# Updates of x ahead of the norms, and the FFN's first three tiles and a mixer's first tile chunk by chunk

### What does this kernel compute?

```python
def _rmsnorm(x, g):
    xf = x.astype(jnp.float32)
    y = xf * lax.rsqrt(jnp.mean(xf * xf, axis=-1, keepdims=True) + EPS)
    return (y * g.astype(jnp.float32)).astype(x.dtype)

def _layer(x, mod, h0, ...):
    shift1, scale1, gate1, shift2, scale2, gate2 = [mod[:, i][:, None, :] for i in range(N_MOD)]
    h = _rmsnorm(x, norm_mix) * (1 + scale1) + shift1
    u = h @ w_in
    xa, ya, xb, xc = jnp.split(u, [D_A, 2 * D_A, 2 * D_A + D_B], axis=-1)
    xa = _dwconv(xa, conv_a_w, conv_a_b, 2, 1)
    ha, h_last = _rg_lru(xa.astype(jnp.float32), h0, lru_wa, lru_ba, lru_wx, lru_bx, lru_lam)
    out_a = (ha * jax.nn.gelu(ya.astype(jnp.float32))).astype(x.dtype)
    out_b = _fourier(xb).astype(x.dtype)
    out_c = _conformer_conv(xc, conv_c_w, conv_c_b, ln_c_g, ln_c_b)
    g_a, g_b, g_c = jnp.split(out_norm, [D_A, D_A + D_B])
    m = jnp.concatenate([_rmsnorm(out_a, g_a), _rmsnorm(out_b, g_b), _rmsnorm(out_c, g_c)], axis=-1)
    x = x + gate1 * (m @ w_out)
    h = _rmsnorm(x, norm_ffn) * (1 + scale2) + shift2
    g_, up = jnp.split(h @ w_gu, 2, axis=-1)
    x = x + gate2 * ((jax.nn.silu(g_) * up) @ w_down)
    return x, h_last
```

### What was edited?

In `tail_pass`, all updates of the three chunks come first in VectorE's program and all squares first in ScalarE's, and the three norms and shifts after them. The FFN's first three tiles are taken chunk by chunk, each chunk with all three tiles, in `ffn_order`; the order of the weight blocks (`plan`) follows it. In a mixer's first tile each chunk's `ya` follows its `xa`, into a bank of the ring "gate"; the next tile's `xa` takes the place that `ya` had between the gates.

```diff
@@ -39,6 +39,7 @@
 _o += 16
 NPV = _o
 
+HEAD = 3
 COLS = {"out1": 3072, "inB": 2048, "dgC": 31 * 128}
 
 
@@ -65,6 +66,17 @@
 
 def ffn_nk(q):
     return 8 if q < 5 else 4
+
+
+def ffn_order(q):
+
+    ts = [q * 8 + tl for tl in range(ffn_nk(q))]
+    if q == 0:
+        return [(t, c) for c in range(3) for t in ts[:HEAD]] + [(t, c) for t in ts[HEAD:] for c in range(3)]
+    return [(t, c) for t in ts for c in range(3)]
+
+
+FFN_ALL = [tc for q in range(6) for tc in ffn_order(q)]
 
 
 def plan():
@@ -103,11 +115,13 @@
             for r in range(2):
                 ev.append((("outC", l, r), flag, True))
         for q in range(6):
-            for tl in range(ffn_nk(q)):
-                t = q * 8 + tl
-                use(("gu", l, t), False)
-                for m in mods_after(l, ("F", t)):
-                    use(("mod",) + m, False)
+            for t, c in ffn_order(q):
+                if c == 0:
+                    ev.append((("gu", l, t), True, False))
+                if c == 2:
+                    ev.append((("gu", l, t), False, False))
+                    for m in mods_after(l, ("F", t)):
+                        use(("mod",) + m, False)
             if q < 5:
                 for r in range(4):
                     use(("down", l, q, r), False)
@@ -496,17 +510,17 @@
                          j == 3 and c == 2).then_inc(*S["cs"].inc(tag, j, c))
 
 
-            def xa(l, n):
+            def xa(l, n, c):
                 b = ("inA", l, n)
-                bv = wblk(b, 16)
-                pe.wait_ge(*landed(b))
-                for c, (t0, W) in enumerate(CH):
-                    if n == 0:
-                        pe.wait_ge(*S["hb"].at(l, 0, c, 15))
-                        if l == 0:
-                            pe.wait_ge(*S["hbv"].at(c, 9))
-                    bk = take("main", ("xa", l, n, c), S["xpad"].at(l, n, c))
-                    dense(bk, W, t0, bv, 0, hb, 16).then_inc(*S["xa"].inc(l, n, c))
+                t0, W = CH[c]
+                if c == 0:
+                    pe.wait_ge(*landed(b))
+                if n == 0:
+                    pe.wait_ge(*S["hb"].at(l, 0, c, 15))
+                    if l == 0:
+                        pe.wait_ge(*S["hbv"].at(c, 9))
+                bk = take("main", ("xa", l, n, c), S["xpad"].at(l, n, c))
+                dense(bk, W, t0, wblk(b, 16), 0, hb, 16).then_inc(*S["xa"].inc(l, n, c))
 
             def gates(l, n, p):
 
@@ -522,7 +536,7 @@
 
             def ya(l, n, c):
                 t0, W = CH[c]
-                bk = take("main", ("ya", l, n, c), S["gel"].at(l, n, c))
+                bk = take("main" if n else "gate", ("ya", l, n, c), S["gel"].at(l, n, c))
                 dense(bk, W, t0, wblk(("inA", l, n), 16), 128, hb, 16).then_inc(*S["ya"].inc(l, n, c))
 
             def y_dft(l, tile, parts):
@@ -576,14 +590,21 @@
                         p_dft(l, 4, k)
 
             def stage_ab(l):
-                xa(l, 0)
+
+                for c in range(3):
+                    xa(l, 0, c)
+                    ya(l, 0, c)
                 for n in range(8):
                     for c in range(3):
                         gates(l, n, 2 * c)
                         gates(l, n, 2 * c + 1)
-                        ya(l, n, c)
-                    if n < 7:
-                        xa(l, n + 1)
+                        if n:
+                            ya(l, n, c)
+                        else:
+                            xa(l, 1, c)
+                    for c in range(3):
+                        if 0 < n < 7:
+                            xa(l, n + 1, c)
                     mods(l, "A", n, 0)
                     fill(l, n)
                     mods(l, "A", n, 1)
@@ -690,19 +711,20 @@
             def ffn(l):
                 for q in range(6):
                     nk = ffn_nk(q)
-                    for tl in range(nk):
-                        t = q * 8 + tl
+                    for t, c in ffn_order(q):
+                        t0, W = CH[c]
                         b = ("gu", l, t)
                         bv = wblk(b, 16)
-                        pe.wait_ge(*landed(b))
-                        for c, (t0, W) in enumerate(CH):
-                            for h in range(2):
-                                if t == 0 and h == 0:
-                                    pe.wait_ge(*S["hb"].at(l, 1, c, 15))
-                                release = S["actb"].at(l, t, c) if h else S["sil"].at(l, t, c)
-                                bk = take("seven", ("gu", l, t, c, h), release)
-                                dense(bk, W, t0, bv, 128 * h, hb, 16).then_inc(*S["gu"].inc(l, t, c, h))
-                        mods(l, "F", t)
+                        if c == 0:
+                            pe.wait_ge(*landed(b))
+                        if t == 0:
+                            pe.wait_ge(*S["hb"].at(l, 1, c, 15))
+                        for h in range(2):
+                            release = S["actb"].at(l, t, c) if h else S["sil"].at(l, t, c)
+                            bk = take("seven", ("gu", l, t, c, h), release)
+                            dense(bk, W, t0, bv, 128 * h, hb, 16).then_inc(*S["gu"].inc(l, t, c, h))
+                        if c == 2:
+                            mods(l, "F", t)
                     if q == 5:
                         return
                     for i in range(48):
@@ -838,15 +860,19 @@
                     act.wait_ge(*S["xst"].at(15, 2))
                 for c in range(3):
                     xpad_in(l, 0, c)
+                for c in range(3):
+                    gelu(l, 0, c)
                 xcb_in(l, 0)
                 for n in range(8):
                     for p in range(4):
                         tanhs(l, n, p)
-                    gelu(l, n, 0)
+                    if n:
+                        gelu(l, n, 0)
                     tanhs(l, n, 4)
                     tanhs(l, n, 5)
-                    gelu(l, n, 1)
-                    gelu(l, n, 2)
+                    if n:
+                        gelu(l, n, 1)
+                        gelu(l, n, 2)
                     exp_a(l, n, 0)
                     exp_a(l, n, 1)
                     square_a(l, n, 0)
@@ -982,23 +1008,19 @@
                         act.wait_ge(*S["xup"].at(l, kind, c, i))
                         norm_square(tag, c, i)
                     root(tag, c, 16)
-                    if c and to is not None:
-                        shift(*to, c - 1)
-                if to is not None:
-                    shift(*to, 2)
+                for c in range(3):
+                    if to is not None:
+                        shift(*to, c)
 
             def ffn(l):
-                for t in range(NHT):
-                    for c, (t0, W) in enumerate(CH):
-                        act.wait_ge(*S["gu"].at(l, t, c, 0))
-                        if t == 0 and c == 0:
-                            act.wait_ge(*S["hb"].at(l, 1, 2, 15))
-                        if c == 0 and t:
-                            act.wait_ge(*S["actb"].at(l, t - 1, 2))
-                        if c == 2:
-                            act.wait_ge(*S["actb"].at(l, t, 0))
-                        act.activation(out=th[:, c % 2, 0:W], in_=ps[:, bank_of[("gu", l, t, c, 0)], 0:W],
-                                       func=AF.Silu, scale=1.0).then_inc(*S["sil"].inc(l, t, c))
+                act.wait_ge(*S["hb"].at(l, 1, 2, 15))
+                for k, (t, c) in enumerate(FFN_ALL):
+                    t0, W = CH[c]
+                    act.wait_ge(*S["gu"].at(l, t, c, 0))
+                    if k >= 2:
+                        act.wait_ge(*S["actb"].at(l, *FFN_ALL[k - 2]))
+                    act.activation(out=th[:, k % 2, 0:W], in_=ps[:, bank_of[("gu", l, t, c, 0)], 0:W],
+                                   func=AF.Silu, scale=1.0).then_inc(*S["sil"].inc(l, t, c))
 
             act.wait_ge(*S["cv"].at())
             act.activation(out=cvth[:], in_=cvt[:], func=AF.Tanh, scale=0.5).then_inc(*S["scth"].inc())
@@ -1116,7 +1138,7 @@
                                              scalar=Amod[:, l, which, kt, CJ[c]:CJ[c] + 1],
                                              in1=ps[:, bank_of[(tag, c)], 0:W],
                                              op0=ALU.mult, op1=ALU.mult).then_inc(*S["nmt"].inc(l, which, c, kt))
-                    if c == 1 and kt == 3:
+                    if c == 0 and kt == 3:
                         norm_prep(tag, 2)
 
             def scale_group(l, g, i):
@@ -1315,9 +1337,8 @@
                         update(bank_of[("tp", l, kind, c, ft)], gate, l, ft, c, (kind, c, ft))
                         if c and ft == 5:
                             norm_prep(tag, c - 1)
-                    if c:
-                        after(c - 1, to)
-                after(2, to)
+                for c in range(3):
+                    after(c, to)
 
             def after(c, to):
                 if to is not None:
@@ -1329,24 +1350,22 @@
```

(24 more changed lines are left out.)

### What did one profiled run look like?

How to read it: one execution, slowest core, us unless ns; L and a number is a source line. 1 busy time by engine, 2 the same in 40 slices (tenths; PEclk the granted TensorE clock), 3 DMA queues, 4 the chain that set the end, 5 groups by cost and what they waited for, 6 DMA issues and landing times.

```text
span 3778.1 us, 56590 instructions; the slowest of 8 cores (3747.3 to 3778.1 us)
## 1 busy us (share of the span) xinstructions
PE 3490.8 (92%) x22898; PEld 1950.2 (52%) x22898; DVE 1350.0 (36%) x1942; ACT 877.9 (23%) x1383; POOL 166.0 (4%) x318
## 2 busy tenths in 40 slices
PE   1399899979999999999997989997999999999996
PEld 1255555545555555555544555554555555555553
DVE  1567614641303021120346772364130313121226
ACT  2277422340000000000037872234000000000003
POOL 0000000000000000000000000000000000000000
PEclk9999899989999999999998999998999999999998
DMA  9757755479594665647372344334333333343423
GB/s 211 126 100 126 154 106 114 91 129 168 90 157 82 108 105 90 113 80 119 70 175 53 61 79 111 78 69 79 63 60 62 62 60 64 57 67 56 68 45 113
DMA packets 67069, 361.03 MB, mean 96 GB/s; under 512 B 7808, under 2 KB 14336, under 8 KB 33024
## 3 DMA queue, kind: packets, MB, share of 16 engines
q0 software_dynamic: 45216, 304.21, 47.5%
q1 hardware_dynamic: 21600, 53.21, 4.2%
HBM read 640.51 MB, written 21.05 MB: 175 GB/s over the span
## 4 chain that ended last, share of the span: by engine, by line
PE 87%; DMA 5%; DVE 4%; issue 2%; another core or an unknown queue 1%; ACT 1%; SPq 0%; DVEq 0%; ACTq 0%; POOL 0%; POOLq 0%
PE ps L413 85%; DMA sb_wr<-ws 2%; DMA sb_x<-xT 1%; PE ps L461 1%; DMA sb_wr<-pstr 1%; DVE sb_x L1329 1%; ACT sb_hb L778 1%; PE ps L443 1%; DVE sb_x L1150 1%; DVE sb_x L1104 0%; DMA sb_m<-ws 0%; DVE sb_m L1115 0%; DVE sb_x L1146 0%; DVE sb_x L1130 0%
## 5 line engine op out<-in xcount | busy, mean ns | idle before, releaser
L413 PE MATMUL ps<-sb_hb,sb_wr 128*128 128x512 bf16 (+1 forms) x7776 | 1438.8, 346 | 19.5 <-DVE sb_m L1223 7.9
L413 PEld LDWEIGHTS ps<-sb_hb,sb_wr 128*128 128x128 bf16 x7776 | 762.7, 99 | 669.7 <-issue 37.6
L413 PE MATMUL ps<-sb_m,sb_wr 128*128 128x512 bf16 (+1 forms) x4488 | 839.6, 345 | 0.5 <-DMA sb_wr<-ws 0.4
L1130 DVE SCALAR_TENSOR_TENSOR sb_x<-ps,sb_modv,sb_x 128x512 f32<-128x512 f32 (+1 forms) x768 | 505.7, 661 | 510.3 <-PE ps L413 488.2
L1347 DVE TENSOR_TENSOR sb_m<-sb_m,ps 128x512 bf16<-128x512 f32 (+1 forms) x264 | 158.2, 599 | 1393.8 <-PE ps L413 1387.5
L1000 ACT ACTIVATE sb_m<-ps 128x512 f32<-128x512 f32 (+1 forms) x264 | 138.9, 526 | 2104.0 <-PE ps L413 2104.0
L413 PE MATMUL ps<-sb_hb,sb_m 128*128 128x512 bf16 (+1 forms) x3360 | 613.7, 345 | 13.4 <-ACT sb_hb L778 7.1
L413 PEld LDWEIGHTS ps<-sb_m,sb_wr 128*128 128x128 bf16 x4488 | 427.6, 98 | 359.7 <-issue 15.6
L413 PEld LDWEIGHTS ps<-sb_hb,sb_m 128*128 128x128 bf16 x3360 | 328.2, 98 | 293.5 <-issue 19.1
L413 PE MATMUL ps<-sb_m 128*128 128x512 bf16 (+1 forms) x2016 | 375.1, 345 | 0.0
L413 PEld LDWEIGHTS ps<-sb_m 128*128 128x128 bf16 x2016 | 193.0, 98 | 158.3 <-issue 2.3
(11 more groups left out here) (111 smaller groups left out, 1423.2 us busy)
## 6 DMA issues: line engine op xcount, KB each, us to landing
sb_wr<-ws POOLq DMA_DIRECT2D x173, 1024.0 KB, 10.4
sb_m<-ws POOLq DMA_DIRECT2D x83, 1024.0 KB, 10.2
sb_x<-xT SPq DMA_DIRECT2D x32, 640.0 KB, 21.9
sb_wr<-ws POOLq DMA_DIRECT2D x16, 768.0 KB, 7.8
sb_x<-xs SPq DMA_DIRECT2D x16, 640.0 KB, 10.9
sb_wr<-pstr POOLq DMA_DIRECT2D x8, 1024.0 KB, 8.0
xs<-sb_x SPq DMA_DIRECT2D x32, 256.0 KB, 5.6
yT<-sb_x SPq DMA_DIRECT2D x32, 256.0 KB, 2.3
```

What stands on the lines that cost most here:

```text
L413: ins = pe.matmul(out, lt, rh, start=(i == 0), stop=(i == len(pairs) - 1))
L1130: dve.scalar_tensor_tensor(out=x[:, ft, t0:t0 + W], in0=ps[:, bank, 0:W], scalar=modc(l, gate, ft, CJ[c]), in1=x[:, ft, t0:t0 + W], op0=AL ...
```

### What were the times without the change?

| | before |
|---|---|
| time, median of 3 | 3,965.71 us (3,761.42 to 4,280.83) |
| the profiled execution | 3,779.64 us |
| its span, slowest core | 3,778.1 us (cores 3,747.3 to 3,778.1 us) |
| PE busy | 3,490.8 us, 92% |
| PEld busy | 1,950.2 us, 52% |
| DVE busy | 1,350.0 us, 36% |
| ACT busy | 877.9 us, 23% |
| DMA moved | 361.03 MB, mean 96 GB/s |
| chain that ended last | PE 87%, DMA 5%, DVE 4% |
| granted clock, by core | 0.979 to 0.983 |

### What was expected?

The prediction took TensorE to bound the kernel (92% busy, DMA second), except around the norms. Its terms, 13 + 0 + 4 + 2 + 3 = 22 us off the profiled 3,779.6 us, gave 3,757 us, range 3,730 to 3,782.

### Faster or slower?

Run time went up by 0.69%.

The change makes the kernel slower: it takes 1.0069 times as long as the kernel before, interval 1.0037 to 1.0101, or some 26 us. Its median is 3,793.6 us (3,789.3 to 4,460.67 in five runs) against 3,965.71 us (3,761.42 to 4,280.83 in five). The ratio compares 3,789.3, 3,792.78 and 3,793.6 us after with 3,761.42 and 3,770.49 us before; the profiled execution after is the one of 3,792.78 us, while that of before, 3,779.64 us, lay 9 to 18 us above those two.

The account below looks back on a forecast made before the run.

Parts of the forecast that it names:

- strongest way to the other side: Whole kernel: drained weight supply, bank wait and bunched final stores outweigh layer 1's start, giving 3,797 us.
- a drained supply of weights: Layer 0's FFN, in the 3,797 us case: the drained weight supply costs 12 us more than it returns.
- a wait for a bank: In the 3,797 us case: the bank wait costs 5 us.
- bunched stores at the end: Kernel's end, in the 3,797 us case: bunched final stores cost 5 us.
- layer 1's start: Layer 1's start, in the 3,797 us case: it gives only 5 us.
- the term of 0 us: Layer 0's FFN, first part: with DMA already full it ends near 941 us, where it ended before; 0 us gained.
- the drain: Layer 0's FFN: five slots full from about 792 us, so DMA idles until about 821 us; then 19 blocks of 6.2 us.
- The FFN starts: Each layer's FFN start: the wait around the norms goes, an estimated 13 us each; layer 1 keeps it, layer 0 doesn't.
- Layer 1's mixer: Layer 1's mixer: ya groups moved ahead save some 9 us, bank 6 delays xa some 5 us; 4 us gained.
- Layer 0's mixer: Layer 0's mixer: 2 us gained.
- The end: Kernel's end: VectorE's multiplies set the time, with some 3 us less of waiting before them.

### Why was the prediction wrong?

The prediction was 3,757 us (range 3,730 to 3,782), 22 us less than the profiled execution of before, 3,779.64 us; the change takes 0.7% more than before (ratio 1.0069, interval 1.0037 to 1.0101), 3,793.6 us in the median. The profiled execution that it was taken from lay 9 to 18 us above the two times of before that the ratio uses, so counted from those the miss is larger. Its strongest way to the other side was 3,797 us: 12 us lost net by a drained supply of weights, 5 by a wait for a bank, 5 by bunched stores at the end, and 5 gained at layer 1's start. The first two happened, at 14.8 and 9.9 us; the stores cost some 0.4 us, and layer 1's start gave 7.6 us.

**The main cause is the chunk by chunk order of layer 0's first three FFN tiles.** It holds three of five weight slots until the third chunk, in a stretch where DMA has no time to spare. After its first loads GpSimd issued nothing for 58.20 us, DMA fell to a share of 0.04 between 800 and 820 us, and TensorE then waited four times, 22.1 us in all, for blocks. With only this order undone the kernel took 3,769.79 us (one run), the same as the kernel before (3,769.15 to 3,773.77 us) and some 20 us less than with the whole change; with only this order changed it took 1.0072 times the kernel before (1.0051 to 1.0094). The second cause is the new order of the mixers' first tile: with the reordered tail passes alone the kernel took 3,752.2 to 3,754.54 us, and with the mixers' order added to them 3,769.79 us, some 16 us more.

**The step that failed.** It is the term of 0 us for the first part (eight tiles) of layer 0's FFN. The prediction saw the drain: DMA idle until some 821 us, then 19 blocks of 6.2 us each. From that it set the end of the part at 941 us, "where it ended before", so 0 us. (821 + 19 x 6.2 is 938.8, and before the part ended at 938.1 us on the profiled core; both were set some 2 to 3 us too late, which cancels.) It measured +14.8 us. The 19 blocks do land in about that time: from 820 to 940 us DMA moved 20.4 MB by the windows, 19 blocks of 1.05 MB. But the end isn't set by the last block. TensorE could go on with the fourth tile only at 853.54 us, and each of the five tiles left takes it 18.9 us, the spacing of GpSimd's issues (872.90, 891.82, 910.73, 929.64 us): 853.54 + 5 x 18.9 = 948.0 us, and VectorE's last multiply of the part ends at 948.5 us. On that core the tail began 8.3 us earlier than on the profiled core of before, so on the clock of the prediction the part ended near 957 us, not 941 (18.7 us later than before on these two cores, 14.8 us by the medians over all). The sum added up the supplier alone after a stall. Where a tile takes as long on TensorE (18.9 us) as its three blocks do on DMA (3 x 6.2 = 18.6 us), a stall at the front goes through to the end in full. TensorE's clock added little to this: its granted clock was 0.66 while it waited, and 32 matmuls of 256 columns took 5.86 us where they had taken 3.66, but behind them TensorE waited for blocks anyway. After the last wait the fourth tile's 96 matmuls took 18.82 us where those of the next tile took 17.47, 1.4 us more. The Trainium skill, "TensorE: Matmul & The Clock Gate", Part 1, has the array at 1.2 GHz when idle and at 2.4 GHz when busy; the trace agrees in that the granted clock fell where TensorE had waited and was 1.00 before.

**The FFN starts.** The prediction took 13 us gained for each, from the tail passes and the chunk order together. TensorE began the FFN of layer 0 54.7 us after the end of the tail's first update instead of 63.1, 8.4 us earlier, and that of layer 1 53.9 instead of 61.7, 7.8 us earlier (medians over the cores). The tail itself ended 10.6 us sooner in layer 0, where the prediction had 13; but after it the first chunk's norm, now behind the last update, had to be waited for, 8.15 us on the profiled core, before the first matmul. In layer 1 the stage ended 7.6 us sooner. With the tail passes alone reordered the two stages gave 7.8 and 5.9 us, and the kernel took 0.9955 times the kernel before (0.9937 to 0.9972). So the mechanism is right, the size was 8, and the chunk order added only some 2 us in layer 1.

**Layer 1's mixer.** PSUM banks are taken in turn from a ring, and the prediction counted it rightly: the first ya (the y half's product of the first tile) asks for bank 6, which the third chunk's norm still reads, and TensorE waited 9.39 us for the norm's last multiply (9.3 to 10.9 us on the eight cores). It took the delay for 5 us and the ya groups moved out of the way for 9 us of gain, so 4 us gained; it measured +9.9 us. Two things are behind that. The third xa came 9.6 us later and not 5: the end of its copy by ScalarE, median over the cores, moved from 4.2 us to 13.8 us behind the last shift. And the 9 us of ya work had not been in the way: the xa (x half) of the next tile, now between the gates, fills the three banks of "main", and the next group waits 6.97 us until ScalarE, busy with the recurrence, has emptied one. With the three ya groups put into banks 3, 4 and 5 the stage went from +9.9 to -1.4 us, and the kernel to 1.0046 (1.0029 to 1.0062), with 7.35 us of this second wait left. With the mixer in its old order it was -1.7 us: without the wait for the bank the reordering of the first tile is worth nothing.

**Layer 0's mixer.** Predicted: 2 us gained. From the first xa's copy to the second tile's gates it takes 53.9 us instead of 48.5, so 5.4 us are lost there; the whole stage is at +3.1 us, with a start that differs between executions by 2 us, and at +7.0 and +7.3 us in the two other kernels with this order, against +1.4 us in the one with the old order and the new tail passes. TensorE was not idle between the chunks there (before, the three xa groups ran as 48 matmuls in 10.93 us without a gap), so the two ya groups ahead of the third xa put the convolution off, and the bank wait behind the gates (6.18 us on the profiled core) takes back what they leave free. This account is read from the traces; no run took the order back in layer 0 alone.

**The end.** Predicted 3 us gained by less waiting on VectorE, measured 0.3. VectorE's multiplies stayed the path, and the 3 us of waiting were not there to be gained: from the last tail's first update to its last multiply VectorE was idle 11.8 us before and 11.2 us after, and busy 60.4 us in both (medians over the cores). The updates come sooner and all 48 multiplies behind them. The stores, 48 of them in 30.38 us, begin only when all updates are done, and the kernel ends 4.9 us behind the last multiply instead of 4.5.

So the sum of 13 + 0 + 4 + 2 + 3 = 22 us gained was, in the same order (layer 1's FFN start, layer 0's, layer 1's mixer, layer 0's, the end), 7.6 - 14.8 - 9.9 - 3.1 + 0.3 = 19.9 us lost.

### What carries over to other kernels?

Reordering so that an engine isn't idle at a start changes for how long its inputs are held: count the slots that are held, the time until the first is released, and whether the supply has spare rate to make that up. If it has none, the lead built up before is the only buffer, and a stall at the front comes out at the end in full; then the time after the stall is what the consumer still has to do, not only what the supplier has. The Trainium skill, "Perfetto Trace Analysis", section Optimization Strategy, says that the most contended engine can change over time in a kernel; here TensorE was full and DMA nearly idle from 800 to 820 us, and the reverse from 820 to 860 us, which windows of 20 us showed. And before work is moved into an idle stretch, look at what it covered where it stood, and at who still reads the bank that it will take.

### What did the runs show of the hardware?

In layer 0's FFN loads of weights ran at 162 to 180 GB/s in windows of 20 us with a DMA share of 1.00 to 1.03, on the kernel before, the changed one and that with only the FFN's order undone. The rate isn't fixed: at the start of layer 1's FFN one such window of the changed kernel has 200 GB/s at a share of 1.01. The bytes are those that arrive: a block of 1 MB lands as bfloat16 and is read as float32, and over the kernel DMA moves 361 MB where HBM is read for 640 MB. So the read side of such a stretch is near 2 x 168 = 336 GB/s, an estimate from these rows. The Trainium skill, "DMA: Bandwidth & Descriptors", section Bandwidth, gives about 358 GB/s as the half of an HBM domain that each of two streaming cores gets. That is close to the estimate, though no run here separated HBM's limit from the DMA engines' own.

The stores at the end went at 335 GB/s, about twice the rate at which weights arrived, in the window of the changed kernel from 3,760 us on (busy us of PE, PEld, DVE, ACT and POOL, granted clock, DMA share, GB/s):

```profile
3760.00:3791.20 31.20, 1.19 (x2) 0.50 (x2) 25.89 (x48) 0.00 (x0) 0.00 (x0) 0.52 0.92 335
```

They write float32 as it stands in SBUF, and 335 GB/s at a share of 0.92 kept up with VectorE, so bunching them cost little: the end moved from 4.5 to 4.9 us behind VectorE's last multiply.
